# Merging the gates of equal experts with one VectorE instruction per slot

**Profiler page.** The page is one execution under the profiler, slowest core; times in us unless marked ns, Lnnn a source line. Parts: engine busy times, 40 slices in busy tenths (PEclk is TensorE's granted clock), DMA queues, the critical chain, the costliest instruction groups (busy, mean ns, idle before and its releaser), DMA issues. The chain is left out here.

```text
span 3833.8 us, 47422 instructions
## 1 busy us (share of the span) xinstructions
PE 3375.1 (88%) x16719; PEld 2866.7 (75%) x16719; DVE 2605.1 (68%) x4637; ACT 1103.4 (29%) x2170; POOL 1772.6 (46%) x1282
## 2 busy tenths in 40 slices
PE   5998799596899989999998689895999997888998
PEld 4998644333478989999998688884887775667776
DVE  3412644264536888999996466665887786988995
ACT  2322243232322211111111222222443333433343
POOL 1000143666300000688887578885888884333320
PEclk9999787686899999999999799997999998999999
DMA  2123099999611125555554699998999998999995
GB/s 78 49 78 126 18 419 371 324 316 324 215 68 60 38 70 170 170 178 167 175 174 130 236 333 354 346 344 304 353 363 345 347 345 310 407 388 400 401 386 181
DMA packets 281863, 945.35 MB, mean 247 GB/s; under 512 B 54432, under 2 KB 155936, under 8 KB 218688
## 3 DMA queue, kind: packets, MB, share of 16 engines
q1 hardware_dynamic: 209280, 583.52, 43.5%
q0 software_dynamic: 70656, 352.78, 24.1%
q10 hardware_dynamic: 1728, 6.49, 0.4%
HBM read 742.76 MB, written 199.45 MB: 246 GB/s over the span
## 5 line engine op out<-in xcount | busy, mean ns | idle before, releaser
L1579 POOL DMA_INDIRECT scratch_gates<-routes_merged,routes_at x768 | 1020.9, 1329 | 631.6 <-DVE routes_merged L1811 363.9
L2037 PE MATMUL val_acc<-n_hi 128*128 128x512 f32 x1536 | 617.3, 402 | 135.0 <-DVE n_lo L2072 132.1
L2038 PE MATMUL val_acc<-n_lo,n_hi 128*128 128x512 f32 x1536 | 609.5, 397 | 0.0
L2039 PE MATMUL val_acc<-n_hi,n_lo 128*128 128x512 f32 x1536 | 608.7, 396 | 0.0
L1626 POOL DMA_INDIRECT sparse_rows<-in_uv_rows,routes_at x256 | 382.4, 1494 | 379.3 <-DVE mixed L1660 322.1
L1637 DVE CUSTOM_DVE_ANT_0 sparse_rows<-sparse_rows,mixed 128x1024 f32<-128x1024 f32 x288 | 350.6, 1220 | 208.4 <-DMA sparse_rows<-in_uv_rows,routes_at 187.2
L2037 PEld LDWEIGHTS val_acc<-n_hi 128*128 128x128 f32 x1536 | 295.1, 192 | 225.5 <-DVE n_lo L2061 147.8
L123 PE MATMUL route_hidden<-n_hi,route_u_both 128*128 128x384 f32 x1280 | 432.5, 338 | 11.5 <-DMA route_u_both<-scratch_u_split 11.5
L124 PE MATMUL route_hidden<-n_lo,route_u_both 128*128 128x384 f32 x1280 | 434.3, 339 | 0.0
L125 PE MATMUL route_hidden<-n_hi,route_u_both 128*128 128x384 f32 x1280 | 432.8, 338 | 0.0
L1660 DVE SCALAR_TENSOR_TENSOR mixed<-sparse_rows,sparse_coef,mixed 128x1024 f32<-128x1024 f32 x288 | 363.7, 1280 | 9.4 <-ACT sparse_coef L1651 9.1
(11 more groups left out here) (288 smaller groups left out, 6225.1 us busy)
## 6 DMA issues: line engine op xcount, KB each, us to landing
val_v_raw<-in_v_rows SPq DMA_DIRECT2D x256, 512.0 KB, 6.9
scratch_u_split<-sb_u_both SPq DMA_DIRECT2D x80, 1024.0 KB, 5.1
route_u_both<-scratch_u_split SPq DMA_DIRECT2D x80, 1024.0 KB, 5.6
scratch_gates<-gate POOLq DMA_DIRECT2D x32, 1536.0 KB, 80.2
val_gate<-scratch_gates SPq DMA_DIRECT2D x256, 192.0 KB, 7.4
val_coef<-scratch_hidden SPq DMA_DIRECT2D x256, 192.0 KB, 7.8
conv<-in_peer_u SPq DMA_DIRECT2D x80, 512.0 KB, 6.0
scratch_hidden<-route_hidden_out SPq DMA_DIRECT2D x160, 192.0 KB
```

Source lines behind the costliest of these rows:

```text
L1579: pool.indirect_dma_start(self.t["gates"].rearrange("c r (l o) -> (c r l) o", o=1), bass.IndirectOffsetOnAxis(ap=self.routes.at[:, i, slot ...
L2037: nc.tensor.matmul(out, c_hi[:, s, tok], v_hi[:, s, to], start=(j == 0), stop=False)
L2038: nc.tensor.matmul(out, c_hi[:, s, tok], v_lo[:, s, to], start=False, stop=False)
L2039: last = nc.tensor.matmul(out, c_lo[:, s, tok], v_hi[:, s, to], start=False, stop=(j == KEYS - 1))
```

**Timings so far.**

| | before |
|---|---|
| median of 3 runs | 3835.93 us (3828.84 to 3840.7) |
| the profiled execution | 3835.56 us, span 3833.8 us |
| TensorE matmul busy | 3375.1 us (88%) |
| VectorE busy | 2605.1 us (68%), 4637 instructions |
| GpSimd busy | 1772.6 us (46%), 1282 instructions |
| granted TensorE clock, mean | 0.922 of full speed |

**Task.**

```python
def peer_rows(xr, wq, k1, k2, u_tab, v_tab):
    ...
    best, flat = lax.top_k(cand, PEER_TOPK)
    row = jnp.take_along_axis(i1, flat // PEER_TOPK, axis=-1)
    col = jnp.take_along_axis(i2, flat % PEER_TOPK, axis=-1)
    expert = row * N_KEYS + col
    gate = jax.nn.softmax(best, axis=-1)
    u_sel = jnp.take(u_tab, expert, axis=0)
    act = jax.nn.gelu(jnp.einsum('lhkd,ld->lhk', u_sel, xr).astype(f32), approximate=False)
    coef = (gate * act).astype(xr.dtype)
    return jnp.einsum('lhk,lhkd->ld', coef, jnp.take(v_tab, expert, axis=0))
```

**Modification.** The merge of one tile took, for each pair of 16-slot chunks, two wide comparisons (16 x 128 elements per partition), two wide multiplications by the gates and two reductions. Now each slot has one instruction of 128 elements: compare all experts with that slot's expert, multiply by the gates, and write the accumulated sum to the slot. The elementwise result goes to one of eight rows of scratch, and each instruction waits for the one eight slots before. The semaphore that GpSimd waits on now counts slots instead of chunks; GpSimd still waits for the whole tile.

```diff
--- before.py
+++ after.py
@@ -74,8 +74,7 @@
 VB = 4
 ZERO_COLS = 3072
 ZERO_DMAS = KEYS * P * DENSE // (P * ZERO_COLS)
-CHUNK_SLOTS = 16
-CHUNKS_OF = HK // CHUNK_SLOTS
+SAME_ROWS = 8
 EXP_AT = (3, 7, 18, 29, 40, 51, 62, 73, 77)
 SCATTER_FROM, ROUTE_SCATTERS = 17, 350
 HIDDEN_SCATTERS = 500
@@ -1573,7 +1572,7 @@
         for i, h, k in self.units[self.done:self.done + count]:
             slot = h * TOPK + k
             if k == 0:
-                pool.wait_ge(self.routes.merged_ready, CHUNKS_OF * (i + 1))
+                pool.wait_ge(self.routes.merged_ready, HK * (i + 1))
                 if h:
                     pool.wait_ge(self.routes.scattered[i], 16 * TOPK * h)
             pool.indirect_dma_start(self.t["gates"].rearrange("c r (l o) -> (c r l) o", o=1),
@@ -1679,7 +1678,7 @@
         best_v, best_i = sb("best_v", [P, PEER_HEADS, TOPK]), sb("best_i", [P, PEER_HEADS, TOPK], U32)
         half_i, half = sb("half_i", [P, 2, PEER_HEADS, TOPK], U32), sb("half", [P, 2, HK])
         rows, expert = sb("rows", [P, 2, HK]), sb("expert", [P, DENSE_TILES, HK])
-        same = sb("same", [P, 2, CHUNK_SLOTS, HK])
+        same = sb("same", [P, SAME_ROWS, HK])
         shifted = sb("shifted", [P, PEER_HEADS, TOPK])
         total = sb("total", [P, PEER_HEADS])
         early = ReadyHidden(nc, t, sb, ps, sem, x_hi, x_lo, EARLY_RETRIEVE, EARLY_ROUTE)
@@ -1795,20 +1794,13 @@
 
                 def merge(i):
 
-                    wide = [P, CHUNK_SLOTS, HK]
-                    for c in range(0, CHUNKS_OF, 2):
-                        pair = [(u, slice((c + u) * CHUNK_SLOTS, (c + u + 1) * CHUNK_SLOTS)) for u in range(2)]
-                        if i or c:
-                            dve.wait_ge(routes.merged_ready, CHUNKS_OF * i + c)
-                        for u, slots in pair:
-                            last = nc.vector.tensor_tensor(same[:, u], expert[:, i].unsqueeze(1).to_broadcast(wide),
-                                                           expert[:, i, slots].unsqueeze(2).to_broadcast(wide), ALU.is_equal)
-                        link(last)
-                        for u, slots in pair:
-                            last = nc.vector.tensor_tensor(same[:, u], same[:, u], routes.gate[:, i].unsqueeze(1).to_broadcast(wide), ALU.mult)
-                        link(last)
-                        for u, slots in pair:
-                            nc.vector.tensor_reduce(routes.merged[:, i, slots], same[:, u], AX.X, ALU.add).then_inc(routes.merged_ready, 1)
+                    for slot in range(HK):
+                        row = same[:, slot % SAME_ROWS]
+                        if i or slot >= SAME_ROWS:
+                            dve.wait_ge(routes.merged_ready, HK * i + slot - SAME_ROWS + 1)
+                        nc.vector.scalar_tensor_tensor(row, expert[:, i], expert[:, i, slot:slot + 1], routes.gate[:, i],
+                                                       ALU.is_equal, ALU.mult,
+                                                       accum_out=routes.merged[:, i, slot:slot + 1]).then_inc(routes.merged_ready, 1)
 
                 dve.wait_ge(ids_landed, 16)
                 for i, at in enumerate(ROUTE_ORDER):
```

**Effect.** Faster: a run takes 1.1% less time than it did.

The changed kernel takes 3790.19 us (median of 4 runs, 3787.82 to 3794.09) against 3834.76 us (4 runs) before: ratio 0.9885, 95% interval 0.9867 to 0.9903. That is 44.6 us faster. The forecast was 3796 us.

What follows compares the result with a forecast made beforehand. The prediction took GpSimd's scatters to end the routing stage, leaving TensorE idle about 45 us; an earlier start and faster pace would save 40 us: 3836 - 40 = 3796 us, 8 times in 10 between 3778 and 3826 us.

Steps and rivals of the forecast that it cites:

- The stage ends on GpSimd, 45 us behind TensorE: Routing stage: GpSimd's last scatter starts at 2134.3 us, TensorE's last matmul at 2089.6 us, so TensorE idles about 45 us.
- A small instruction takes 0.25 us and a merge 32 us, so the scatters start 23 us sooner: First merge of the routing stage: 128 small operations replace 24 wide ones taking 55.2 us, so GpSimd begins 23 us earlier.
- The small instructions may still slow the scatters; they end near 2080 us: Routing stage: two-input small operations slow scatters for less time; the scatters end between 1970 and 2112 us, some 2080 expected.
- the forecast's middle: End of the routing stage's scatters: some 2080 us expected, between 1970 us (all at 1.27 us) and 2112 us (same 591 us).
- VectorE is done about 140 us earlier: Routing stage: with shorter merges, VectorE finishes all six merges about 140 us earlier.
- TensorE ends the stage at about 2095 us and 40 us are saved: End of the routing stage: TensorE, not GpSimd, finishes last, at about 2095 us with its last stores, taking 40 us off.
- Later stages simply move forward: Stages after routing: their scatters and gathers are the same, so they only start earlier.
- the second mechanism: Routing stage: besides starting earlier, the scatters gain pace over their average 1.69 us from start to start.

**Why the prediction was right.**

The main cause of the measured 44.6 us: the routing stage ended on GpSimd, which issued its last scatter about 45 us after TensorE had begun its last matmul of the stage, and the change makes the 350 scatters end ahead of TensorE (2028.9 us against 2087.1 us), so that TensorE's idle time before the next stage falls from 54.7 to 13.2 us. Leaving the last 36 scatters out of the kernel before, with its wide merges untouched, gave 44.6 us too.

Point by point:

- *The stage ends on GpSimd, 45 us behind TensorE.* Right, and shown by the run with 36 scatters fewer. That reading came from comparing the last starts of two engines in one stage; the chain of waits, dominated by later stages, names GpSimd for other scatters.
- *A small instruction takes 0.25 us and a merge 32 us, so the scatters start 23 us sooner.* Nearly exact: 0.274 us, 35.1 us, and the first scatter at 1521.0 us instead of 1543.6 us. About 20 of these 22.6 us are the change's; the stage itself began 2.5 us sooner. With the first merge alone in the new form the kernel was 24.4 us faster, but in its trace only 15.1 us of that came from TensorE's wait at the end of the stage (39.6 us instead of 54.7 us); 9 us lay ahead of the stage, where nothing had been changed. So the early start by itself is worth about 15 us. It isn't needed: with the first merge wide and the others new the gain was 45.1 us.
- *The small instructions may still slow the scatters; they end near 2080 us.* The direction was right and the size too careful: the forecast's middle left the small instructions most of the wide ones' harm. A scatter takes 2.0 to 2.2 us beside a wide two-input operation and 1.06 us beside a small one, against 0.97 us beside an idle VectorE. About 83 scatters lost 1.1 us each before, and 125 lose 0.09 us each after: 82 us less, most of the 91 us by which the scatters' busy time fell. The gaps between them grew by 7 us, so their run became 84 us shorter. They end at 2028.9 us. The 51 us by which the forecast of that end missed did not touch the time, because TensorE ends the stage in either case.
- *VectorE is done about 140 us earlier.* Wrong. The last merge ended 22 us sooner (1983.0 us instead of 2005.5 us), about what one merge was shortened by, and all of VectorE's work in the stage ended 2.6 us sooner. Each tile waits for ScalarE's exponentials, which are placed at fixed tiles of TensorE's work, and that wait rose from 26.9 to 146.9 us. The step treated VectorE as free running; its waits before, small as they were, already named ScalarE. Since VectorE does not end the stage, the time did not suffer: here, as with the scatters' end, the forecast was spared by TensorE's being next to end the stage.
- *TensorE ends the stage at about 2095 us and 40 us are saved.* Right: the next stage began at 2094.6 to 2095.5 us, and TensorE's idle time fell by 41.5 us. The other 5 us between the two profiled spans are small differences in other stages.
- *Later stages simply move forward.* Right: from the first matmul of the next hidden stage to the last one of the value stage, 1675.9 us before and 1673.1 us after.

The strongest rival to the second mechanism was that GpSimd is quicker because VectorE works less. With half of the small instructions repeated, VectorE was busy for 445.75 us of a 500 us stretch (before 469.88, after 371.71), and the kernel kept its whole gain, 46.5 us, with the last scatter starting at 2043.8 us. So it is the form of the VectorE instruction beside a scatter that sets the scatter's duration, not the amount of VectorE work.

What counts in that form is how long the single instruction lasts. In the traces a scatter that starts while a two-input instruction is running ends about 0.85 us after that instruction's end: all 113 such scatters of the stage before, whose wide operations last about 2.25 us, and 122 of 124 after, whose merge instructions have records of 0.35 us. The scatters beside merge instructions start about 0.22 us before the end of one and so take 1.06 us. A scatter that starts beside a wide operation has 1 to 2 us to wait out. The instructions that follow in the dense stream do not hold it up again.

The Trainium skill ("GPSIMD Engine Reference", Key points) says that GpSimd shares its SBUF interfaces with VectorE and that instructions with two SBUF inputs contend. The trace agrees: 2.0 to 2.2 us beside two inputs, 0.97 us beside the one-input reduction, and the small instructions, which have two inputs as well, hold a scatter up by the same pattern, for 0.09 us. Their accumulator read-outs are not what lets GpSimd through: in the next stage of the kernel after, 35 of the 37 scatters that started with over 0.3 us left of a two-input multiply-and-sum of 1024 elements (1.22 us, with a read-out of its own) ended 0.8 to 0.95 us after its end too. No run varied the length of the merge instruction alone, so this reading rests on the times in the traces.

**What to carry to other kernels.**

Find the engine that ends a stage by comparing the last start of every engine in that stage, not by busy shares; then a change is worth at most the distance to the next engine, here 45 us of the 106 us that GpSimd gained. When VectorE and GpSimd's indirect DMAs run side by side, look at the DMA's duration beside each VectorE operation, and at the time from that operation's end to the DMA's: here a DMA waited for the end of the one two-input operation that was running. Splitting long two-input operations into short ones can speed up GpSimd even where VectorE gains little. And a faster engine only gets ahead if nothing it waits for is paced by another one.

**What was not expected of the hardware.**

- A scatter of 128 gates takes 0.97 us beside a wide one-input reduction and 2.0 to 2.2 us beside wide two-input operations; beside a dense stream of two-input instructions of 128 elements it takes only 1.06 us. With two inputs, long or short, it ends about 0.85 us after the instruction that was running when it started.
- The accumulator read-out is an instruction of its own (a record of 82 ns), but instruction and read-out together take 0.274 us a slot, less than the 347 ns that the instruction's own record shows: consecutive records overlap, so a sum of record lengths overstates such a stream. The Trainium skill ("VectorE: DVE Perf Modes", the section on two Vector instructions with no wait between them) counts an accumulator output as two instructions, and the trace agrees: 768 of each.
